# A hybrid RWKV-7 / short-conv / PEER block: where the low-rank weights of the second span are split, and where the last activations of a V group are split

**Profile.** The page is one execution under the profiler, slowest core; times in us unless marked ns, Lnnn a source line. Parts: engine busy times, 40 slices in busy tenths (PEclk is TensorE's granted clock), DMA queues, the critical chain, the costliest instruction groups (busy, mean ns, idle before and its releaser), DMA issues.

```text
span 3578.2 us, 56358 instructions
## 1 busy us (share of the span) xinstructions
PE 3309.2 (92%) x24502; PEld 2875.3 (80%) x24502; DVE 2863.5 (80%) x3396; ACT 1037.7 (29%) x1127; POOL 968.7 (27%) x516
## 2 busy tenths in 40 slices
PE   8999999899889997787999898999999999999997
PEld 6889987788668886643888887888888888888886
DVE  3875544499899769966699767888998999999996
ACT  2552223111023001100000433334434444444443
POOL 0000000012421332223122002344454545455450
PEclk9999999999999999898999999999999999999998
DMA  3442225588889997689788568899999999999995
GB/s 136 142 142 88 88 77 200 203 333 314 301 327 335 397 415 260 228 318 385 291 311 335 213 244 332 313 384 381 387 394 370 378 392 393 390 387 397 394 394 215
DMA packets 177271, 1071.92 MB, mean 300 GB/s; under 512 B 16257, under 2 KB 49153, under 8 KB 49409
## 3 DMA queue, kind: packets, MB, share of 16 engines
q0 software_dynamic: 73728, 536.90, 38.6%
q1 hardware_dynamic: 100992, 514.64, 37.7%
q10 hardware_dynamic: 2304, 16.78, 1.1%
HBM read 1047.29 MB, written 20.97 MB: 299 GB/s over the span
## 4 chain that ended last, share of the span: by engine, by line
PE 49%; DVE 33%; DMA 9%; issue 6%; ACT 3%; POOL 1%; DVEq 0%; SPq 0%; ACTq 0%
PE bank L699 11%; DVE gath L1374 7%; DVE acc L1380 6%; PE bank L735 4%; PE bank L997 4%; PE bank L999 4%; PE bank L998 4%; DMA gath<-in_peer_u,pick_i 3%; PE bank L960 3%; PE bank L695 2%; PE bank L969 2%; PE bank L971 2%; PE bank L970 2%; PE bank L696 2%; PE bank L697 2%
## 5 line engine op out<-in xcount | busy, mean ns | idle before, releaser
L1903 POOL DMA_INDIRECT gath<-in_peer_v,pick_i x256 | 639.5, 2498 | 902.7 <-DVE acc L1380 795.3
L699 PE MATMUL bank<-hT,ring 128*128 128x256 f32 (+1 forms) x3680 | 809.6, 380 | 6.2 <-ACT hT L1102 3.0
L699 PEld LDWEIGHTS bank<-hT,ring 128*128 128x128 f32 x3680 | 694.4, 190 | 111.0 <-ACT hT L1102 3.2
L1903 POOL DMA_INDIRECT gath<-in_peer_u,pick_i x256 | 329.0, 1285 | 1629.4 <-DVE dots L1374 886.4
L1374 DVE CUSTOM_DVE_ANT_0 gath<-gath,h 128x2048 f32<-128x2048 f32 x256 | 583.9, 2291 | 92.5 <-DMA gath<-in_peer_u,pick_i 87.0
L1380 DVE SCALAR_TENSOR_TENSOR acc<-gath,gates,acc 128x2048 f32<-128x2048 f32 x256 | 600.3, 2345 | 7.2 <-DMA gath<-in_peer_v,pick_i 4.4
L969 PE MATMUL bank<-h_r,S_r 128*128 128x256 f32 x1664 | 472.5, 284 | 31.2 <-DVE ring_r L1815 9.2
L970 PE MATMUL bank<-hT_r,S_r 128*128 128x256 f32 x1664 | 469.6, 282 | 0.0
L997 PE MATMUL bank<-S_r,yT_r 128*128 128x512 f32 x1024 | 406.1, 397 | 43.4 <-DVE S_r L1830 15.8
L999 PE MATMUL bank<-S_r 128*128 128x512 f32 x1024 | 403.1, 394 | 0.0
L1815 DVE TENSOR_TENSOR ring_r<-ring,S_r 128x2048 fp32r<-128x2048 f32 x142 | 324.2, 2283 | 47.4 <-ACT S_r L1314 47.4
(11 more groups left out here) (313 smaller groups left out, 5355.8 us busy)
## 6 DMA issues: line engine op xcount, KB each, us to landing
ring<-in_w_in SPq DMA_DIRECT2D x96, 1024.0 KB, 5.0
ring<-in_peer_uT SPq DMA_DIRECT2D x84, 1024.0 KB, 9.6
ring<-in_peer_v SPq DMA_DIRECT2D x78, 1024.0 KB, 8.1
ring<-in_wq SPq DMA_DIRECT2D x64, 1024.0 KB, 6.4
ring<-in_w_out SPq DMA_DIRECT2D x32, 1024.0 KB, 6.1
ws<-in_peer_v SPq DMA_DIRECT2D x24, 1024.0 KB, 8.0
ws<-in_peer_uT SPq DMA_DIRECT2D x22, 1024.0 KB, 10.7
S<-in_peer_v SPq DMA_DIRECT2D x22, 1024.0 KB, 8.0
```

Of the source, the lines that this page charges most:

```text
L699: mm = pe.matmul(banks[i % 4][:, 0:n], ring[:, slot, k * P:(k + 1) * P], rhs(k), start=(k == 0), stop=(k == KT - 1))
L1903: pool.indirect_dma_start(gath[:, slot, :], None, A[("peer_u", "peer_v")[table]], bass.IndirectOffsetOnAxis(ap=pick_i[:, b, k:k + 1], axis ...
```

**Starting point.**

| what | value |
|---|---|
| time, median of 3 runs | 3570.17 us (3564.21 to 3571.71) |
| the profiled execution: time, span | 3580.05 us, 3578.2 us |
| TensorE matmul (PE) busy | 3309.2 us, 92% |
| VectorE (DVE) busy | 2863.5 us, 80% |
| ScalarE (ACT) busy | 1037.7 us, 29% |
| GpSimd (POOL) busy | 968.7 us, 27% |
| mean TensorE clock granted | 0.971 of full |
| chain that ended last, by engine | PE 49%, DVE 33%, DMA 9%, issue 6%, ACT 3% |

**Reference program.**

```python
h = rms_norm(x, norm_mix)
dh = token_shift(h) - h
xw, xa, xg = (h + dh * mu_lora[i] for i in range(3))
w_log = -softplus(-(w0 + tanh(xw @ w1) @ w2)) - 0.5        # w1: 2048 x 64
a = sigmoid(a0 + (xa @ a1) @ a2)                           # a1: 2048 x 64
g = sigmoid(xg @ g1) @ g2                                  # g1: 2048 x 160
...                                                        # RWKV-7 scan, convolution, output projection
x = x + mix
h2 = rms_norm(x, norm_ffn)
# PEER: 8 heads, two halves of 128 keys, top 16 of 256 pairs, softmax gates
act = gelu(h2 . u[expert]) * gate
x = x + sum over picks of act * v[expert]
```

**Patch.** Two things are moved, with some repacking around each. First, `split_lora(1)` runs inside span 0's picks, after the sixteenth side's maxima and ahead of the last head's combination, instead of after all picks. For that the product goes to other storage: 14 of its 16 blocks to `yT`, the last two behind `lora_cur`; the four VectorE instructions become eight on the same elements. ScalarE waits for all of span 0's picks before it writes the buffers of span 1's mixing stage. VectorE's gathered rows in span 1 are dealt out anew: 14 instead of 19 behind the split, 46 instead of 44 in the scan, 44 instead of 42 in the picks. Second, the activations of V1 and V15 are multiplied by their gates at tile 3 of V0 and tile 1 of V14 (before: tile 6 of each), and split one piece at a time behind the tiles that last read the piece's place in `act_hi_r`; their gates are loaded earlier to match. The other fourteen groups keep their points.

```diff
-ROWS = {"low": 19, "head": 36, "conv": 42, "scan": 44, "gate": 4, "w_out": 26, "norm2": 6,
-        "side": 42}
+ROWS = {"low": 14, "head": 36, "conv": 42, "scan": 46, "gate": 4, "w_out": 26, "norm2": 6,
+        "side": 44}
...
-GATES_AT = [("U", AHEAD - 1, GROUP - 1), ("V", 0, GROUP - 2)] + [("U", _g + 1, 1) for _g in range(2, GROUPS - 1)]
-GATES_AT += [("V", GROUPS - 2, GROUP - 2)]
-ACT_SPLIT_AT = [GATES_AT[0], ("V", 0, GROUP - 1)] + [("U", _g + 1, 2) for _g in range(2, GROUPS - 1)]
-ACT_SPLIT_AT += [("V", GROUPS - 2, GROUP - 1)]
-OLD, LAST_IN_H2, X_SPLIT = 2 * GROUP, 4 * GROUP + 2, 4 * GROUP + 4
+GATES_AT = [("U", AHEAD - 1, GROUP - 1), ("V", 0, 3)] + [("U", _g + 1, 1) for _g in range(2, GROUPS - 1)]
+GATES_AT += [("V", GROUPS - 2, 1)]
+PIECES_AT = {TILES.index(at) + (1 if at[0] == "U" and at[1] >= AHEAD else 0): [(_g, i) for i in range(GROUP // 2)]
+             for _g, at in enumerate(GATES_AT) if _g not in (1, GROUPS - 1)}
+for _g, _js in ((1, (4, 5, 6, 8)), (GROUPS - 1, (2, 4, 6, 8))):
+    for _i, _j in enumerate(_js):
+        PIECES_AT[TILES.index(("V", _g - 1, 0)) + _j] = [(_g, _i)]
+G_LOAD_AT = [("U", AHEAD - 1, 4), ("V", 0, 3)] + [("V", _g - 1, 5) for _g in range(2, GROUPS - 1)]
+G_LOAD_AT += [("V", GROUPS - 2, 0)]
+OLD, LAST_IN_H2, X_SPLIT = 2 * GROUP, 4 * GROUP + 1, 4 * GROUP + 3
...
-        lora_prev = S[:, BLOCKS * D + KT * LORA:BLOCKS * D + 2 * KT * LORA].rearrange("p (k n) -> p k n", k=KT)
+        LORA_K = D * BLOCKS // LORA
+        lora_far = S[:, BLOCKS * D + KT * LORA:BLOCKS * D + 2 * KT * LORA].rearrange("p (k n) -> p k n", k=KT)
+        lora_near = [yT[:, :, :].rearrange("p k t -> p (k t)")[:, 0:LORA_K * LORA].rearrange("p (k n) -> p k n", k=LORA_K),
+                     S[:, BLOCKS * D + KT * LORA:BLOCKS * D + (2 * KT - LORA_K) * LORA].rearrange("p (k n) -> p k n", n=LORA)]
+        LORA_SPLIT = [4, 12]
...
+                if span:
+                    act.wait_ge(pick, PICK_SPAN)
                 for h in range(PAIRS):
                     n = span * PAIRS + h
...
-            def act_split_hi(g):
+            def act_split_hi(g, i):
                 act.wait_ge(act_made, g + 1)
                 if g:
-                    act.wait_ge(ring_used, tiles_used("V", g - 1, GROUP - 1))
+                    act.wait_ge(ring_used, tiles_used("V", g - 1, 2 * i + 1))
...
+            def split_lora(span):
+                step = chain(lora_split, LORA_SPLIT[0] if span else 0)
+                dve.wait_ge(lora_loaded, 16 * (span + 1))
+                parts = [(0, LORA_K, lora_near[0]), (LORA_K, KT, lora_near[1])] if span else [(0, KT, lora_far)]
+                for j, (c0, c1) in enumerate(((0, 64), (64, 128), (128, LORA))):
+                    for k0, k1, prev in parts:
+                        mu = v("mu_lora", j * KT + k0, k1 - k0).unsqueeze(2).to_broadcast([P, k1 - k0, c1 - c0])
+                        step(dve.tensor_tensor(prev[:, :, c0:c1], lora_cur[:, k0:k1, c0:c1], mu, ALU.mult))
+                for k0, k1, prev in parts:
+                    step(dve.tensor_tensor(lora_cur[:, k0:k1, :], lora_cur[:, k0:k1, :], prev, ALU.subtract))
...
                     rows_at(s // 2, s % 2)
+                    if span == 0 and s == SIDES - 1:
+                        split_lora(1)
...
-                if (kind, g, j) in ACT_SPLIT_AT:
-                    act_split_lo(ACT_SPLIT_AT.index((kind, g, j)))
+                for piece in PIECES_AT.get(t, ()):
+                    act_split_lo(*piece)
```

More of the change, by code:

```diff
@@ L333, in hymba, with lora_prev @@
         lora_cur = S[:, BLOCKS * D:BLOCKS * D + KT * LORA].rearrange("p (k n) -> p k n", k=KT)
-        lora_prev = S[:, BLOCKS * D + KT * LORA:BLOCKS * D + 2 * KT * LORA].rearrange("p (k n) -> p k n", k=KT)
+        LORA_K = D * BLOCKS // LORA
[3 more added lines that the diff above has]
+        LORA_SPLIT = [4, 12]
+        def lora_prev(span, k):
+            return lora_far[:, k, :] if span == 0 else lora_near[k // LORA_K][:, k % LORA_K, :]
         chan = [S[:, i * PAIRS * SPAN:(i + 1) * PAIRS * SPAN].rearrange("p (h t) -> p h t", h=PAIRS)
@@ L664, in _ @@
                 sp.dma_start(ring_of[slot], src).then_inc(ring_ready[slot], 16)
[L665 to L668, removed]
+                if (kind, g, j) in G_LOAD_AT:
+                    load_G(G_LOAD_AT.index((kind, g, j)))
             load_gain()
@@ L762, in _ @@
                     tile(span, j, j, lambda k: hT_v[:, k, :], WID)
-                pe.wait_ge(lora_split, 4 * (span + 1))
+                pe.wait_ge(lora_split, LORA_SPLIT[span])
                 if span:
@@ L771, in _ @@
                         pe.matmul(out, lora_cur[:, k, c0:c1], hT_v[:, k, PAD:PAD + SPAN], start=(k == 0), stop=False)
-                        mm = pe.matmul(out, lora_prev[:, k, c0:c1], hT_v[:, k, PAD - 1:PAD - 1 + SPAN],
+                        mm = pe.matmul(out, lora_prev(span, k)[:, c0:c1], hT_v[:, k, PAD - 1:PAD - 1 + SPAN],
                                        start=False, stop=(k == KT - 1))
@@ L1320, in x2_split_hi @@
                 act.activation(x2_hi_r[:, ks, :], hT_v[:, ks, PAD:PAD + SPAN], ACT.Copy).then_inc(x2_hi_made, 1)
-            def act_split_hi(g):
+            def act_split_hi(g, i):
                 act.wait_ge(act_made, g + 1)
                 if g:
-                    act.wait_ge(ring_used, tiles_used("V", g - 1, GROUP - 1))
+                    act.wait_ge(ring_used, tiles_used("V", g - 1, 2 * i + 1))
                 else:
                     act.wait_ge(stage_stored[1], 16 * (STAGES // 2))
-                for i in range(PAIRS_G):
-                    cs = slice(i * 512, (i + 1) * 512)
-                    act.activation(act_hi_r[:, cs], act_g[act_at(g)][:, cs], ACT.Copy).then_inc(act_hi_made, 1)
+                cs = slice(i * 512, (i + 1) * 512)
+                act.activation(act_hi_r[:, cs], act_g[act_at(g)][:, cs], ACT.Copy).then_inc(act_hi_made, 1)
             for t in range(2 * GROUP, len(TILES)):
@@ L1341, in _ @@
                     x2_split_hi(t - X_SPLIT)
-                if (kind, g, j) in ACT_SPLIT_AT:
-                    act_split_hi(ACT_SPLIT_AT.index((kind, g, j)))
+                for piece in PIECES_AT.get(t, ()):
+                    act_split_hi(*piece)
                 if t == (ROWS_END + 1) * GROUP + 5:
@@ L1489, in _ @@
                     norm_and_turn()
[L1491 to L1496, removed]
+                if span == 0:
+                    split_lora(0)
                 rows_over(span, 0, 1, ROWS["low"])
@@ L1823, in x2_split_lo, with act_split_lo @@
                                   ALU.subtract).then_inc(x2_lo_made, 1)
[L1825 to L1831, removed]
+            def act_split_lo(g, i):
+                cs = slice(i * 512, (i + 1) * 512)
+                dve.wait_ge(act_hi_made, g * PAIRS_G + i + 1)
+                dve.tensor_tensor(act_lo_r[act_at(g)][:, cs], act_g[act_at(g)][:, cs],
+                                  act_hi_r[:, cs].bitcast(F32), ALU.subtract).then_inc(act_lo_made, 1)
             def hots(n):
```

**After the run.** Faster: a run takes 0.59% less time than it did.

The changed kernel takes 3554.39 us, the median of 20 runs (3543.14 to 3565.81), against 3575.72 us for the kernel before in 20 runs beside it (3564.21 to 3584.86). The ratio is 0.9941, with a 95% interval of 0.9930 to 0.9952: 0.6% faster, about 21 us. The profiled execution took 3556.33 us.

What follows compares the result with a forecast made beforehand. TensorE was taken to bound the kernel at all three places, standing still for a late VectorE. The terms, 8 for the early split with its moved rows, 4 for V1 and 11 for V15, sum to 23 us: 3547 us, range 3537 to 3560.

Steps and rivals of the forecast that it cites:

- The wait at the head of span 1: Start of span 1: TensorE's 13.55 us wait for the low-rank weights' split goes; both engines ready 12 to 13 us sooner.
- Two rows more in the scan: Span 1's scan: VectorE is busy 184.82 of 210 us, so two more gathered rows cost their time, 4 to 5 us.
- Two rows more in the picks: Span 1's picks: two more gathered rows run beside a busy TensorE and should cost nothing.
- V1: First matmuls of this V group: TensorE's 4.33 us wait for activations goes; 4 us counted, low-clock matmuls included.
- stalls for the moved product: Earlier tiles, where the gates' product of 2.28 us now falls: it may hold TensorE by 1 or 2 us.
- V15: First matmuls of this V group: TensorE's 11.43 us wait for activations goes; 11 us counted, low-clock matmuls included.

**Why the total came out and its parts did not.**

The change makes the kernel about 21 us faster (ratio 0.9941, 0.9930 to 0.9952). The gain comes from the dense experts, where V1 and V15, the two V groups that follow directly on a V group, no longer wait for their activations; the early split of span 1's low-rank weights gives nothing that can be measured. The forecast of 23 us held the total by luck, because two errors cancelled: it gave 8 us to the split and 15 us to the two V groups. The split with its new deal of gathered rows (span 0's leftover work, 2.29 us of VectorE each), alone, measured a ratio of 1.0007 (0.9994 to 1.0021); the gates' half alone, V1's and V15's activations as changed and the split and the rows as before, measured 0.9957 (0.9935 to 0.9979), and in the whole change's trace the two V groups bring 20.4 us (6.4 and 14.0). In time the forecast said 3547 us and 3554.39 were measured; 5.5 of the 7 us between them are the kernel before, which took 3570.17 us in the three runs that the forecast started from and 3575.72 in the twenty beside the changed one.

**The wait at the head of span 1.** Forecast: TensorE's 13.55 us wait for the split goes, and with five rows fewer both engines come 12 to 13 us sooner to the mixing stage. That step was right in the whole change: the scan begins 14.0 us nearer. But the split alone doesn't bring it. With the early split and the rows dealt as before, VectorE came to the mixing stage at 988.0 us, against 973.6 us with the new deal, and TensorE, ready early, waited 28.1 us there, where it waited 10.8 us in the kernel before. VectorE sets the pace at the head, the wait that stood in TensorE's profile was one of two in a row that VectorE ended, and moving the split inside VectorE's own queue changes nothing for VectorE. The early arrival is bought mostly with the five rows taken away. No run took the rows away and left the split late; an estimate from the trace of the kernel before is that this could have won at most the 10.8 us that TensorE waits at the mixing stage, which leaves some 3 of the 14.0 us to the split.

**Two rows more in the scan.** Forecast: 4 to 5 us. Measured: 7.7 us from the start of the scan to the first U tile with both halves, 7.3 us with the split half alone, and nothing with the old deal. That the rows cost time there was right; their price alone is less sure. Some 2 us of the 7.7 and 7.3 lie behind the scan, at the first query tiles, where the granted clock was 0.67 over 6 us in the changed kernel and 1.00 in the kernel before; the gates' half alone, with the rows dealt as before, had 0.70 there too. And head and scan trade: in the changed kernel with V15's pieces put back into one go, which leaves this part of the program as it is, the scan began 16.7 us nearer and 10.7 us were given back. Both stretches together bring 6.3, 6.1 and 6.0 us in these three kernels, where the forecast counted 8.

**Two rows more in the picks.** Forecast: free, since TensorE is busy there. This step was wrong. It looked at TensorE being busy and not at which engine ends the stretch. VectorE's picks were ready only 1.3 us before TensorE needed them in the kernel before; two rows are 4.6 us. With them TensorE waits 3.2 us for the end of the picks, its granted clock over 12 us behind that is 0.86 instead of 1.00, and 4.5 us are lost, in the whole change and in the split half alone alike. So the 14.0 us at the head are paid back with 7.7 and 4.5 us, and 1.9 us are left at the first V group. The missed step explains 4.5 of the 6 us by which this part was overrated.

**V1.** Forecast: 4 us for a wait of 4.33 us. Measured: 6.4 us with both halves, 7.6 us with the gates' half alone. The wait went entirely, and so did the low clock behind it, which the forecast had named but offset against stalls for the moved product that did not come.

**V15.** Forecast: 11 us for a wait of 11.43 us. Measured: 14.0 us in all four kernels that split V15's activations piece by piece, the wait and the low clock together, with no stall in V14 but the three of 0.6 to 0.7 us that were there before. What the 11.43 us were made of is shown by two runs. With the pieces made in one go at the end of V14, and only the product early, the wait was 7.20 us; with the pieces as before and two gathered rows, 4.80 us, put behind them, it was 6.18 us. In the kernel before, ScalarE had all four pieces rounded 2.8 us after V14's last matmul, and VectorE, without an idle moment, took up the first only 10.6 us after it. So most of the wait was VectorE's queue ahead of the first piece, and only the rest the single buffer that ScalarE may write after V14's last matmul: the two falls, 4.2 and 5.2 us, would leave it some 2 us if they add up (an estimate). Making the pieces one by one takes both away; neither of the other two does.

**The low clock.** Behind waits of 4.33 and 11.43 us the granted clock of the next 6 us was 0.51 and 0.53, about the lower of TensorE's two levels, 1.2 GHz. The windows of the kernel before, behind V1's and V15's waits:

```profile
2233.00:2239.00 6.00, 5.55 (x13) 4.39 (x14) 6.00 (x6) 0.20 (x1) 5.12 (x1) 0.51 0.67 250
3520.00:3526.00 6.00, 5.23 (x13) 4.15 (x14) 4.63 (x6) 0.00 (x0) 0.00 (x0) 0.53 0.00 0
```

The same places after the change, at full clock with 29 and 28 matmuls in place of 13:

```profile
2224.00:2230.00 6.00, 6.00 (x29) 4.95 (x28) 6.00 (x3) 2.44 (x2) 1.85 (x1) 1.00 1.01 421
3499.00:3505.00 6.00, 6.00 (x28) 4.96 (x27) 6.00 (x6) 2.44 (x2) 0.00 (x0) 1.00 0.91 352
```

That is worth some 2.5 us at each place beyond the wait itself: after V15's first matmul the changed kernel wins another 2.4 us. The Trainium skill, "TensorE: Matmul & The Clock Gate", section "Wait — 56ns, not 53.3ns?", puts the starts of back-to-back matmuls of 512 columns 426.7 ns apart with the array cold and 215.7 ns warm; the traces here agree for the low clock, 0.43 us, and have 0.23 us at the full one, some 5% more.

**What stays open.** Every stretch above is read from one profiled execution of each kernel. Between V1 and the end of V14 the profiled executions differ by up to 10 us from one kernel to the next in code that is almost the same, and no run here says why; the twenty runs of the changed kernel alone spread from 3543.14 to 3565.81 us. That the early split gains something with the four rows in the convolution is likely, not certain: with the four rows there the whole change measured 0.9927 (0.9907 to 0.9947), and its trace stands 6.9 us ahead of the kernel before at the first V group instead of 1.9 us, but the intervals overlap.

**What to carry to other kernels.**

Before counting a wait of the busiest engine as gain, look at who ends its next wait: if it is the same engine, the work has to leave that engine's queue, and moving it ahead in the same queue moves the wait. Work dealt to another stage is free only where that stage's end does not hang on it; a busy share says nothing on this, the slack at the next hand-over does. For a wait at the seam of two groups, read the whole queue of the engine that ended it: here a sum, a tile's split and three gathered rows stood ahead of the piece that was waited for, and the shared buffer was only the smaller part.

**What the runs showed of the hardware.**

VectorE's idle time in the convolution did not make gathered rows free: the DMA engines were busy all the time there (share 1.00, 406 GB/s), and with four rows more VectorE's waits for gathers rose from 22.7 to 41.3 us while its waits for TensorE fell from 24.4 to 7.4 us. TensorE then waited 14.8 instead of 4.4 us at the start of the scan, 2.6 us for each row, more than a row's 2.29 us. That the gathers came late because the DMA engines were full is likely; no run with them less busy shows it.
